# Adaptive modulation with the conditions as the stationary operand, another order in the prologue, and the first head's keys and queries loaded earlier

## What was changed

- The shift and scale matmuls: the stationary operand was a 128x128 piece of `w_ada` and the moving one the two conditions (128 matmuls of 2 columns). Now the conditions are stationary and a row piece of `w_ada` moves (32 matmuls of 512 columns). The result is a row per condition, which is copied out of PSUM and turned by 16 small matmuls against a 2x2 identity. `w_ada` is loaded in row pieces of 8 KB for each partition instead of eight runs of 1 KB.
- The gate matmuls in head 1: 64 of 256 columns become 32. Their result is copied as two rows, written to DRAM and read back to all partitions; bias and scale are applied in four VectorE operations of 1024 columns in head 3.
- Token tiles have 8 buffers instead of 6; `T` of a group comes ahead of `n` of the next but one.
- Block 7 has no `x` units; their places now take projections of the other heads, and the places after the last of them are left out.
- Head 0's `qT` and `kT` lie over the LRU's inputs and are loaded in block 7. Its values and gates, and head 1's four tensors, are loaded after the last `s` unit. Values come in two parts.

```diff
@@ order_to_attention
+        out.append(("T", 0, g + 1))
         if g + 2 < 9:
             out.append(("n", 0, g + 2))
-        out.append(("T", 0, g + 1))
...
-    dots = 8 * BLOCK.count(".")
+    last = [n if n[0] != "x" else "." for n in BLOCK[:max(i for i, n in enumerate(BLOCK) if n[0] == "x") + 1]]
+    last += [n for n in BLOCK[len(last):] if n != "."]
+    dots = 7 * BLOCK.count(".") + last.count(".")
...
-        for name in BLOCK:
+        for name in BLOCK if j < 7 else last:
@@ sync_prog
+                elif part == "first" and (j, a) == (7, 0):
+                    e.wait_ge(conv_mm, 8 * N_CONV)
+                    e.wait_ge(xl_mm, 72)
+                    e.wait_ge(gate_mm, 8 * N_SET)
+                    e.wait_ge(ckT_mm, 8)
...
+                    e.dma_start(out=qT[0], in_=qT_d[0]).then_inc(ld_q[0], 16)
+                    e.dma_start(out=kT[0], in_=kT_d[0]).then_inc(ld_k[0], 16)
+                elif part == "heads" and (j, a) == (7, 3):
+                    e.wait_ge(sg_mm, 40)
...
+                    head_vg(0)
+                    head_qk(1)
+                    head_vg(1)
...
             attention_staged(e)
-            head(0)
-            head(1)
             lru_over(e)
...
+                if J == 2 * NJOB:
+                    e.wait_ge(gm_ok, 4)
+                    e.dma_start(out=gm_d, in_=gm[0:2, :]).then_inc(st_gm, 16)
+                    e.wait_ge(st_gm, 16)
+                    e.dma_start(out=Gs, in_=bass.AP(gm_d.tensor, gm_d.offset, [[0, 128], [1024, 2], [1, 1024]])).then_inc(ld_gm, 16)
@@ pool_prog
-                e.dma_start(out=wa[pi % 2], in_=wada_v[:, :, pi * 256:(pi + 1) * 256]).then_inc(ld_wa[pi % 2], 16)
+                e.dma_start(out=wa[pi % 2], in_=wada_v[:, pi, 0:2048]).then_inc(ld_wa[pi % 2], 16)
@@ dve_prog, modulation
-                after(e.tensor_tensor(modAB, bank(3)[:, 0:32].rearrange("p (a b) -> p a b", b=2), bcast_last(bss, 2), ALU.add))
+                for c in range(4):
+                    e.tensor_copy(mrow[0:2, c * 512:(c + 1) * 512], bank(c)[0:2, :]).then_inc(mrow_ok, 1)
+                e.wait_ge(modT_mm, 1)
+                after(e.tensor_tensor(modAB, bank(7)[:, 0:32].rearrange("p (a b) -> p a b", b=2), bcast_last(bss, 2), ALU.add))
@@ dve_prog, gate
-                T.mark(e.tensor_tensor(Gs[:, 0, qs], bank(7)[:, 0:256], bg_t[:, qs], ALU.add))
-                v = T.mark(e.tensor_tensor(Gs[:, 1, qs], bank(7)[:, 256:512], bg_t[:, qs], ALU.add))
...
+                e.tensor_copy(gm[0:2, pc * 256:(pc + 1) * 256], bank(7)[0:2, 0:256]).then_inc(gm_ok, 1)
@@ pe_prog
-                for o2 in range(2):
-                    oc = pi * 2 + o2
-                    ins = mm8(bank(3)[:, oc * 2:oc * 2 + 2], lambda kc: wa[pi % 2][:, kc, o2 * 128:(o2 + 1) * 128],
-                              lambda kc: cs_a[:, kc, :])
+                for c in range(4):
+                    ins = e.matmul(bank(c)[0:2, :], lhsT=cs_a[:, pi, :], rhs=wa[pi % 2][:, c * 512:(c + 1) * 512], start=pi == 0, stop=pi == 7)
                 ins.then_inc(mod_mm, 1)
...
+            for oc in range(16):
+                e.wait_ge(mrow_ok, oc // 4 + 1)
+                ins = e.matmul(bank(7)[:, oc * 2:oc * 2 + 2], lhsT=mrow[0:2, oc * 128:(oc + 1) * 128], rhs=id2[0:2, :], start=oc == 0,
+                               stop=True, skip_group_check=True)
+            ins.then_inc(modT_mm, 1)
...
-                ins = e.matmul(bank(7)[:, j * 256:(j + 1) * 256], lhsT=csb[:, kc, j, :], rhs=wa2[pc % 2][:, kc, :],
-                               start=kc == 0 and j == 0, stop=kc == 7, skip_group_check=True)
-                if j == 1 and kc == 7:
+                ins = e.matmul(bank(7)[0:2, 0:256], lhsT=cs_a[:, kc, :], rhs=wa2[pc % 2][:, kc, :], start=kc == 0, stop=kc == 7)
+                if kc == 7:
                     ins.then_inc(gmod_mm, 1)
```

More of the change, by code:

```diff
@@ L132, in order_to_attention @@
             elif name[0] == "x":
-                if j + 1 < 8:
-                    out.append(("x", j + 1, int(name[1])))
+                out.append(("x", j + 1, int(name[1])))
             else:
@@ L246, in build_program @@
     ident = ar.alloc([128], BF16)
+    id2 = ar.alloc([2], F32)
     pmat = ar.alloc([128], BF16)
@@ L274, in build_program @@
     t_st = ar.alloc([512], BF16)
-    ckb = ar.alloc([4, 128], BF16)
     wqk = ar.alloc([8, 256], BF16)
     wvg = ar.alloc([8, 256], BF16)
+    wLs = ar.alloc([8, 128], BF16)
+    q0_base = ar.off
     wLx = ar.alloc([8, 128], BF16)
-    wLs = ar.alloc([8, 128], BF16)
     wG = [ar.alloc([4, 128], BF16) for _ in range(2)]
+    ckb = ar.alloc([4, 128], BF16)
+    k0_base = ar.off
     xl = ar.alloc([T_S + 4 + 2 * 260], BF16)
@@ L307, in build_program @@
     rstd = ar.alloc([36], F32)
-    wa = [ar.alloc([8, 256], F32) for _ in range(2)]
-    xt = [ar.alloc([1024], F32) for _ in range(6)]
+    wa = [ar.alloc([2048], F32) for _ in range(2)]
+    mrow = wa[0]
+    xt = [ar.alloc([1024], F32) for _ in range(8)]
     xn = [ar.alloc([1024], BF16) for _ in range(8)]
@@ L315, in build_program @@
     ar.off = hbase
[L316 to L323, removed]
-    assert ar.off <= abase
+    vh = [ar.alloc([40, 130], BF16)]
+    gatt = [ar.alloc([20, 128], F32)]
+    ar.off = head1_base = hbase + 36864
+    vh.append(ar.alloc([40, 130], BF16))
+    gatt.append(ar.alloc([20, 128], F32))
+    kT1 = ar.alloc([5120], BF16)
+    qT1 = ar.alloc([NTOK], BF16)
+    assert ar.off <= abase
+    ar.off = q0_base
+    qT = [ar.alloc([NTOK], BF16), qT1]
+    assert ar.off <= k0_base
+    ar.off = k0_base
+    kT = [ar.alloc([5120], BF16), kT1]
+    assert ar.off <= lbase
     ar.off = abase
@@ L337, in build_program @@
     mixo = [ar.alloc([512], BF16) for _ in range(2)]
-    csb = ar.alloc([8, 2, 128], F32)
     bg_t = ar.alloc([1024], F32)
     gpo_t = ar.alloc([1024], F32)
-    assert ar.off <= lbase
+    gm = ar.alloc([1024], F32)
+    assert ar.off <= q0_base
     ar.off = lbase
@@ L351, in build_program @@
     xr = [ar.alloc([1024], F32) for _ in range(3)]
-    assert ar.off <= head0_end
-    ar.off = head0_end
+    assert ar.off <= head1_base
+    ar.off = head1_base
     yt = [ar.alloc([1024], F32) for _ in range(2)]
@@ L409, in build_program @@
     for pc in range(4):
-        for q in range(16):
-            G_AFTER[NST + 36 * pc + 30 + q] = (pc, q // 8, q % 8)
+        for q in range(8):
+            G_AFTER[NST + 36 * pc + 30 + 2 * q] = (pc, q)
     def x_off(c, s=0):
@@ L429, in build_program @@
         ld_wa = [sem("ld_wa%d" % i) for i in range(2)]
-        ld_xt = [sem("ld_xt%d" % i) for i in range(6)]
+        ld_xt = [sem("ld_xt%d" % i) for i in range(8)]
         ld_wqk = sem("ld_wqk")
@@ L452, in build_program @@
         ld_v = [sem("ld_v%d" % i) for i in range(2)]
+        ld_v2 = [sem("ld_v2%d" % i) for i in range(2)]
         ld_g = [sem("ld_g%d" % i) for i in range(2)]
@@ L469, in build_program @@
         mod_mm = sem("mod_mm")
+        mrow_ok = sem("mrow_ok")
+        modT_mm = sem("modT_mm")
         modAB_ok = sem("modAB_ok")
@@ L531, in build_program @@
         mixo_ok = sem("mixo_ok")
-        csb_ok = sem("csb_ok")
+        gm_ok = sem("gm_ok")
+        st_gm = sem("st_gm")
+        ld_gm = sem("ld_gm")
         gmod_mm = sem("gmod_mm")
@@ L579, in tile_load @@
                 src = xs[ti * 128:(ti + 1) * 128, :] if ti < 32 else xp[(ti - 32) * 128:(ti - 31) * 128, :]
-                if ti >= 6:
-                    e.wait_ge(xn_ok, ti - 5)
-                e.dma_start(out=xt[ti % 6], in_=src).then_inc(ld_xt[ti % 6], 16)
+                if ti >= 8:
+                    e.wait_ge(xn_ok, ti - 7)
+                e.dma_start(out=xt[ti % 8], in_=src).then_inc(ld_xt[ti % 8], 16)
             def table(k):
@@ L591, in table, with head_qk, head_vg @@
                 e.dma_start(out=stab[k % 3], in_=rope_ssin[:, g * 512:(g + 1) * 512]).then_inc(ld_tab[k % 3], 16)
-            for ti in range(6):
+            def head_qk(h):
+                p = h % 2
+                e.dma_start(out=qT[p], in_=qT_d[h]).then_inc(ld_q[p], 16)
+                e.dma_start(out=kT[p], in_=kT_d[h]).then_inc(ld_k[p], 16)
+            def head_vg(h):
+                p = h % 2
+                e.dma_start(out=vh[p][:, 0:16, :].rearrange("p a b -> p (a b)"), in_=v_d[h][:, 0:2080]).then_inc(ld_v[p], 16)
+                e.dma_start(out=vh[p][:, 16:40, :].rearrange("p a b -> p (a b)"), in_=v_d[h][:, 2080:5200]).then_inc(ld_v2[p], 16)
+                e.dma_start(out=gatt[p].rearrange("p a b -> p (a b)"), in_=g_d[h]).then_inc(ld_g[p], 16)
+            for ti in range(8):
                 tile_load(ti)
@@ L596, in sync_prog @@
                 table(k)
-            for part, j, a in merged(("load", "n", 0), ("table", "p", 1), ("kq", "p", 4), ("t", "t", 3), ("P", "P", 3), ("K", "K", 3),
-                                     ("V", "V", 3), ("G", "G", 4), ("L", "L", 3)):
```

(84 more changed lines are left out.)

24 lines of the change are left out of this document (5 added, 19 removed).

## What the kernel has to compute

```python
def modulation(cond, w_ada, b_ada):            # cond: 1024 values, w_ada: 1024 x 3072
    m = silu(cond) @ w_ada + b_ada
    shift, scale, gate = split(m, 3)
    return shift, scale, gate

def sublayer(x, shift, scale, gate, ...):      # once for the latent tokens, once for the context
    h = rms_norm(x, g_pre) * (1.0 + scale) + shift
    p = h @ w_in
    q, k, v, g_att, x_lru, g_lru = split(p)
    q, k = axial_rope(q), axial_rope(k)        # latent tokens only
    k_all, v_all = concat(cache, own)          # latent tokens only
    o = softmax(q1 k1) v - lam * softmax(q2 k2) v          # 8 heads
    att = rms_norm(o) * (1 - lam_init) * silu(g_att)
    u = centred_conv(x_lru)                    # 8 blocks of 128 channels
    lru = (scan_forward(u) + scan_backward(u)) * silu(g_lru)
    out = concat(att, lru) @ w_out
    return x + gate * rms_norm(out, g_post), k, v, final_states
```

## The kernel as it stood

| what | value |
|---|---|
| time, median of 2 runs | 2515.93 us |
| the profiled execution's own time | 2512.95 us |
| its span on the slowest core (core 6) | 2511.4 us |
| spans of the eight cores | 2491.0 to 2511.4 us |
| PE busy | 2175.2 us (87%) |
| ACT busy | 1785.2 us (71%) |
| DVE busy | 1113.5 us (44%) |
| chain that ended last | PE 50%, ACT 20%, DVE 14%, issue 10%, DMA 4% |

### Profiler output for the unedited kernel

How to read it: one execution, slowest core, us unless ns; L and a number is a source line. 1 busy time by engine, 2 the same in 40 slices (tenths; PEclk the granted TensorE clock), 3 DMA queues, 4 the chain that set the end, 5 groups by cost and what they waited for, 6 DMA issues and landing times.

```text
span 2511.4 us, 54477 instructions; the slowest of 8 cores (2491.0 to 2511.4 us)
## 1 busy us (share of the span) xinstructions
PE 2175.2 (87%) x19568; PEld 1327.6 (53%) x19568; DVE 1113.5 (44%) x2412; ACT 1785.2 (71%) x2302; POOL 360.7 (14%) x269
## 2 busy tenths in 40 slices
PE   5759887879787888884999999999999999999697
PEld 5645453626354444553665565656566556666343
DVE  1363758575656676674124233242324323242321
ACT  1343656565647566574998888999999999999311
POOL 1211313121221313121200100000000000000143
PEclk9877788989898999997999999999999999999899
DMA  7664434334242525224702102020200202002285
GB/s 247 159 180 95 114 61 114 78 92 92 80 97 72 114 66 127 65 86 128 182 6 85 33 4 81 6 81 4 76 11 6 82 4 81 6 8 56 55 231 171
DMA packets 179750, 209.69 MB, mean 83 GB/s; under 512 B 77088, under 2 KB 138784, under 8 KB 176416
## 3 DMA queue, kind: packets, MB, share of 16 engines
q1 hardware_dynamic: 128208, 163.18, 21.0%
q0 software_dynamic: 51280, 43.03, 9.4%
HBM read 164.08 MB, written 62.05 MB: 90 GB/s over the span
## 4 chain that ended last, share of the span: by engine, by line
PE 50%; ACT 20%; DVE 14%; issue 10%; DMA 4%; POOL 1%; DVEq 1%; ACTq 0%; SPq 0%; POOLq 0%
PE psum L1399 16%; ACT arena L934 12%; PE psum L1382 10%; PE psum L1219 9%; PE psum L1448 6%; PE psum L1276 5%; DVE arena L1086 2%; PE psum L1324 2%; ACT arena L917 2%; ACT arena L910 1%; DVE arena L1109 1%; ACT arena L925 1%; PE psum L1418 1%; DVE arena L1115 1%; DMA arena<-w_ada 1%
## 5 line engine op out<-in xcount | busy, mean ns | idle before, releaser
L934 ACT ACTIVATE arena<-psum 128x1024 bf16<-128x1024 f32 (+1 forms) x1184 | 1091.6, 1067 | 79.0 <-PE psum L1382 76.6
L1399 PE MATMUL psum<-arena 128*128 128x129 bf16 x9344 | 727.9, 222 | 6.2 <-DVE arena L1134 3.6
L1399 PEld LDWEIGHTS psum<-arena 128*128 128x128 bf16 x9344 | 534.2, 98 | 257.7 <-issue 255.6
L1219 PE MATMUL psum<-arena 128*128 128x512 bf16 (+1 forms) x2048 | 504.7, 399 | 50.9 <-DVE arena L955 15.5
L1382 PE MATMUL psum<-arena 64*128 64x512 bf16 (+1 forms) x2368 | 462.8, 381 | 52.1 <-ACT arena L934 30.6
L1219 PEld LDWEIGHTS psum<-arena 128*128 128x128 bf16 (+1 forms) x2048 | 235.6, 132 | 289.0 <-issue 142.9
L1134 DVE COPY arena<-psum 128x387 f32<-128x387 f32 (+1 forms) x120 | 54.5, 510 | 576.5 <-PE psum L1399 576.5
L1276 PE MATMUL psum<-arena 128*128 128x128 bf16 x3840 | 250.5, 229 | 23.4 <-DVE arena L1058 6.5
L1276 PEld LDWEIGHTS psum<-arena 128*128 128x128 bf16 x3840 | 241.6, 103 | 49.2 <-issue 33.7
L1382 PEld LDWEIGHTS psum<-arena 64*128 64x128 bf16 x2368 | 136.1, 93 | 207.4 <-issue 96.9
L758 POOL TENSOR_TENSOR arena<-arena 128x512 bf16<-128x512 f32 x96 | 135.4, 1411 | 406.1 <-DVE arena L1032 406.1
(11 more groups left out here) (126 smaller groups left out, 1988.1 us busy)
## 6 DMA issues: line engine op xcount, KB each, us to landing
arena<-xs SPq DMA_DIRECT2D x48, 512.0 KB, 6.9
arena<-rope_cos SPq DMA_DIRECT2D x64, 256.0 KB, 2.9
arena<-rope_ssin SPq DMA_DIRECT2D x64, 256.0 KB, 3.6
arena<-w_ada POOLq DMA_DIRECT2D x12, 1024.0 KB, 10.2
v_d<-arena SPq DMA_DIRECT2D x80, 130.0 KB, 2.0
arena<-v_d SPq DMA_DIRECT2D x8, 1300.0 KB, 12.2
kT_d<-arena SPq DMA_DIRECT2D x80, 128.0 KB, 2.9
g_d<-arena SPq DMA_DIRECT2D x40, 256.0 KB, 2.5
```

The costliest lines, as they stand in the source:

```text
L934: e.activation(out=Et[n % NE][:, :, 0:nq], in_=psum[:, 2 * ss_:2 * ss_ + 2, 0:nq], func=AF.Exp, scale=0.125).then_inc(e_ok, 1)
L1219: ins = e.matmul(out, lhsT=lhsT_of(kc), rhs=rhs_of(kc), start=kc == 0, stop=kc == 7)
L1399: ins = e.matmul(region(r), lhsT=Et[n % NE][:, m, qs * 128:(qs + 1) * 128], rhs=v_tile(n), start=opens(n, r), stop=kt == nkt - 1, skip_gro ...
```

## Forecast, written ahead of the run

The prediction put three places on the path: modulation, handover to attention and head 1's gate. Gains of 14 + 4 + 22 + 14 us, about 1 lost, made 53 us and a forecast of 2463 us, range 2440 to 2490.

## Timing with the edit

Change in run time: -1.5%.

The kernel takes 2474.75 us (median of 11 runs) beside 2511.43 us for the kernel before (10 runs): ratio 0.9853, 95% interval 0.983 to 0.9875, so 37 us or 1.5% faster. The prediction was 2463 us with a range of 2440 to 2490 us; the time lies in the range, but the gain of over 2%, which had the larger chance (0.54), did not come.

The account below looks back on a forecast made before the run.

Parts of the forecast that it names:

- the gain of over 2%: Whole kernel: faster by over 2%, that is below 2465.6 us; chance 0.54.
- The gate's mechanism: Head 1, TensorE full: the gate's 128 instructions cost 0.21 us each; half of them go, gaining 14 us.
- The modulation: Prologue's start, ending at 82 us, set by TensorE: fewer, wider matmuls leave the transfers as bound; gain 14 us.
- the handover: LRU to attention: early head 0 loads end TensorE's waits, scores and exponentials run ahead during the tail; gain 22 us.
- the new order of the prologue: Prologue: the new order of T and n gains perhaps 4 us more.
- new VectorE work: Head 3: the new VectorE operations cost up to 3 us.
- the end of the last piece near 60 us: Modulation: transfers bound, two buffers, some 11 us a load, so the last w_ada piece comes near 60 us.
- the way to lose: Block 7's denser projections lengthen the chain to the last scan beyond all gains, modulation still ending at 82 us: about 2520 us.

## Looking back

### Why the prediction was right, and which of its terms were not

The time fell from 2511.4 to 2474.8 us where 2463 us were forecast, inside the range of 2440 to 2490 us. The sum of the forecast gains was 53 us and 37 us came, so the chance that leaned to a gain of over 2% missed. The gate's mechanism was right and its size too small. The modulation gave 2 of 14 us, the handover 12 of 22 us, and a loss of 9 to 15 us had no term at all. That the total lies in the range owes something to luck: the gate gave 4 to 6 us more than its term, and the new order of the prologue some 8 us more, which hid most of that loss.

**The main cause: the gate matmuls.** They were expected to give 14 us, less up to 3 us for new VectorE work. With the new gate alone the kernel took 2494.7 us, 20 us less (ratio 0.9921), and the attention, from first to last value matmul, went from 1151.1 to 1133.6 us, as in the full change (1133.3 us). The mechanism was the one expected: before, TensorE was full while these matmuls stood between the steps, at 125 exponentials in 144 us instead of one each 0.93 us. Only the size was off. At 0.93 us each, the steps that the old gate's 143.6 us covered would have taken about 114.6 us (123 steps, and one gate matmul in 64 of them), so it cost 29.0 us; now 122 steps take 125.6 us, which is 11.9 us more than 113.7. Halving the instructions saved more than half. The likely reason, argued from the numbers and not tried apart, is that TensorE has some idle time in a plain step (144.7 busy of 150 us) and that a gate matmul now stands in every second step. The four VectorE operations of 1.2 us each in head 3 left no mark that shows: the attention, with them in it, shortened by the 18 us that the gate's own stretch did.

**The modulation, expected at 14 us, and 4 us more for the new order of transposes and normalisation.** In the full change the first transpose came 2.0 us earlier (medians of the cores; 4.5 us as a mean over all cores of three kernels with the old form and five with the new one) and the prologue's transposes took 2.4 us less. The step that failed is the end of the last piece near 60 us, followed by 8 us of copying and turning. Measured, as medians of the cores: matmuls start at 17.5 us, they take 35.9 us instead of the 27 us expected, and waits for w_ada take 20.8 us, which puts the last piece at about 74 us; copying and turning took about 5 us. The matmuls after the longer waits ran at a lower clock: on the slowest core the granted clock was 0.55 where a piece took 6.6 us after 13.8 us of waiting, 0.70 where one took 5.1 us after 2.5 us, and 1.00 where one took 3.6 us after 1.2 us. The Trainium skill describes this in "TensorE: Matmul & The Clock Gate", section "HAM oscillation — how this bites in real kernels": bursts shorter than the wait for the next operand start at the low clock again and again. The trace agrees for the longer waits. But the low clock was not what held the modulation back. With dummy matmuls in the waits the matmuls took 31.4 us, and the first transpose stayed at 79.2 us: the transfers set the end. On the slowest core the third piece took 16.5 us to land, with the DMA engines fully busy beside the token tiles, and the later ones on the chain about 8 us each, two buffers deep. The old form had hidden much of those transfers behind 55 us of matmuls, so most of what the matmuls gave up turned into waits (10.7 to 20.8 us). The new form alone made the kernel 11 us faster (2503.9 us, ratio 0.9957), of which the modulation's stretch explains about half.

**A loss that was not foreseen: token loads in front of stores.** The change also gave the token tiles eight buffers and moved their loads eight places up in SyncE's program. With six buffers and the loads at their old place the changed kernel took 2463.3 us, a ratio of 0.9793 against 0.9853, which is 15 us less (9 us less than the kernel with the dummy matmuls, which ran beside it), and the stretch from first to last transpose took 104.0 us against 113.3. A load that waits for its buffer holds up the stores behind it. In the changed kernel ScalarE waited 22.7 to 26.8 us for gate stores in that stretch, on every core; in the kernel before and with six buffers not at all. The Trainium skill says in "DMA: Bandwidth & Descriptors", section "Anatomy of one DMA — SWDGE (gpsimd) path", that "any semaphore wait happens on the issuing sequencer before dispatch"; here SyncE issues, and the trace agrees, with SyncE waiting 116.2 us in all, up to 58.0 us at a time, at that one line (99.2 and 46.1 us before). What is left is the new order of transposes and normalisation, which by the difference of the kernels is worth about 12 us (115.7 to 104.0 us), three times the 4 us expected; no run has it alone. The buffers and early loads took back 9 of them. The prediction had treated the order and the buffers as one small gain, and had counted the extra token tiles only as traffic beside w_ada: with six buffers the first transpose stayed at 79.2 us, so that was not their cost.

**The handover, expected at 22 us.** The stretch from block 0's convolution to the first value matmul shortened by 12 us (825.8 and 122.6 us became 810.8 and 125.2). The step that failed is that removing the waits for head 0 (about 15 to 18 us for the keys on every core, up to 3 us for the values) gives all of it back; the 22 us were even more than the 20.5 us of waits on the slowest core. With the loads put back behind all stores the changed kernel took 2485.6 us, so they are worth 9.5 us. Behind the wait stood VectorE's own tail: TensorE still waits 3.7 us for it ahead of the first scores, so the scores did not run ahead of it as expected. That accounts for a part of the difference; the rest stays open. Block 7's new pattern, in which projections of other heads fill places that were empty in the last LRU block, alone made the kernel 4.5 us faster (2508.2 us, ratio 0.9982). It takes 20.4 us out of blocks 0 to 6 and puts 13.2 us into the rest. The prediction had named block 7's denser work only as the way to lose and had no term for it in the sum; the lengthening came, and the shortening before it was larger. Seen only at block 7, the early loads look worthless (122.6 to 125.2 us), as the pattern had added there what the loads took away.

**The account.** By stretches it closes: attention 17.8, blocks and handover 12.4, transposes and the way to block 0 2.8, modulation 2.0 make 35 of the 37 us. By single changes it closes less well. Gate 20, modulation alone 11, early loads 9.5 and pattern 4.5 make 45 us, and the new order less the cost of the buffers should add 2 more. Each of these is uncertain by some 3 to 6 us; with 4.5 us for the modulation, as its own stretch has it, they make 41.

**What stays open.** Whether the token buffers or the place of their loads does the harm was not tried apart. Why blocks 0 to 6 differ by up to 5 us between kernels that are alike there (805.4 to 810.8 us) is not known, nor is where the other half of the modulation's 11 us comes from.

### What to carry to other kernels

Before pricing a cheaper form of work that hides a stream of transfers, work out when its last byte can land with the new waits; here 19 us of saved matmul time turned into 10 us of new waits. A load put earlier in an engine's issuing program is not free: the stores behind it inherit its wait, and here the harm showed up on another engine, as some 25 us of ScalarE's waiting for stores. When work is moved between stages, compare the stages' lengths over all cores, since a stage that looks unchanged may hide a gain and a loss of the same size.

### What the runs showed of the hardware

- A float32 matmul is two instructions. For 256 moving columns the pair adds 0.43 us (27.5 us over 128 instructions before); for 512 columns a piece of 8 instructions takes 3.6 us at granted clock 1.00 and 6.6 us at 0.55. For 2 moving columns and 128 stationary ones an instruction still takes 0.22 us (6.97 us for 32), close to its weight load: the gate's loads of 128 float32 columns took 191 ns, those of 2 columns 82 ns.
- The granted clock column showed 1.00 from 18 to 25 us while the instructions took 0.80 us each, as long as at the lower level; with dummy matmuls ahead, which ended 1.4 to 3.1 us before them, the first two pieces took 7.0 us on four cores and 8.7 us on the other four, instead of 8.5 to 9.8 us.
